# Splitting the first modulation group of a two-layer trunk: scale first, shift behind the first weights, a bias for two blocks

### Which function is being tuned?

```python
sh1, sc1, g1, sh2, sc2, g2 = jnp.split((jax.nn.silu(c) @ mod_w[l] + mod_b[l])[:, None, :], 6, axis=-1)
csh1, csc1, cg1, csh2, csc2, cg2 = jnp.split(jax.nn.silu(c_ctx) @ mod_w[l] + mod_b[l], 6)
h = modulate(rms_norm(x, norm1_g[l]), sh1, sc1)       # rms_norm(x) * (1 + sc1) + sh1
hc = modulate(rms_norm(cx, norm1_g[l]), csh1, csc1)
q, k, v, glu = jnp.split(h @ w_in, cuts, axis=-1)     # even layer; the same w_in for hc
a, gte = jnp.split(glu, 2, axis=-1)
hdn = depthwise_conv(a * jax.nn.sigmoid(gte), dw_w, dw_b)
```

### What was edited?

The first group's eight chunks of modulation weights are cut the other way: four with scale's columns for two row tiles each, then, behind the first weight block, four with shift's columns. The gain is made from scale alone, and `Hhi`, `Hlo` first hold the scaled input without shift. The first two weight blocks (gate 0 and value 0) are multiplied with it. TensorE takes three of the four shift chunks inside the first block and the fourth behind it, and in the middle of the second block it multiplies both weight blocks with the shift vectors (64 matmuls of 4 or 2 columns); the result is a bias that ScalarE adds in the sigmoid of gate 0 and VectorE adds to value 0. ScalarE and VectorE then write `Hhi` and `Hlo` once more, with shift, for the eight blocks that follow. A separate scaling pass on VectorE (`x_rms`) is gone.

```diff
-        stream = [("mod", 0, 0, k) for k in range(KD)]
+        stream = [("mod", 0, 0, k) for k in range(4)]
         for n, (_, src, col) in enumerate(blocksA):
             stream.append(("w", src, 0, KD, col, BC))
+            if n == 0:
+                stream += [("mod", 0, 0, k) for k in range(4, KD)]
...
+                    if (l, j) == (0, 0):
+                        rows_, cols_ = 2 * P * (k % 4), P * (SC1 if k < 4 else SH1)
+                        sp.dma_start(raw_block(r, 2, D), tiles(a["mod_w"][l, rows_:rows_ + 2 * P, cols_:cols_ + D]))\
+                            .then_inc(raw_loaded[r % RAW_SLOTS], 16)
+                        return
...
+            def shifted_hi():
+                for f in range(KD):
+                    if f == 0:
+                        act.wait_ge(s("shift_ready"), 1)
+                    if f < KD - 1:
+                        act.wait_ge(s("h_used"), f + 1)
+                    else:
+                        act.wait_ge(block_done, 2)
+                    for v in range(2):
+                        cols = slice(v * LAT, (v + 1) * LAT)
+                        ins = A(Hhi[:, f, cols], n_h0[:, f, cols], ACT.Identity, bias=mod[:, 0, SH1 + f, v:v + 1])
+                    ins.then_inc(s("h2_hi"), 1)
...
-                split(n + 1)
+                if n != 1:
+                    split(n + 1)
+                if n == 0:
+                    split(2)
                 lo = 2 * (n % 2)
                 if kind in ("g", "k", "q"):
                     act.wait_ge(block_done, n + 1)
-                if kind == "g":
+                if n == 0:
+                    act.wait_ge(s("bias_ready"), 1)
+                    for i in range(2):
+                        for v in range(2):
+                            cols = slice(v * LAT, (v + 1) * LAT)
+                            ins = A(sgate[:, i, cols], acc[:, i, cols], ACT.Sigmoid, bias=bias_of[:, 0, i, v:v + 1])
+                    ins.then_inc(read_act, 1)
+                    shifted_hi()
...
+            def first_scale():
+                dve.wait_ge(mod_used, 4)
+                V_.tensor_copy(modc[:, 0:256], pmod[:, 0:256]).then_inc(s("modc_ready"), 1)
+                dve.wait_ge(s("modT_done"), 1)
+                mod_half(SC1)
+                for v in range(2):
+                    step(V_.scalar_tensor_tensor(out=gain[:, 0, :, v], in0=mod[:, 0, SC1:SC1 + KD, v], scalar=1.0,
+                                                 in1=vec[:, N1G:N1G + KD], op0=ALU.add, op1=ALU.mult))
+                V_.memset(ysum[:, 0:1], 0.0).then_inc(s("mod_ready"), 1)
+            def first_shift():
+                dve.wait_ge(mod_used, KD)
+                V_.tensor_copy(modc[:, 0:256], pmod[:, 0:256]).then_inc(s("shift_copied"), 1)
+                dve.wait_ge(s("shift_T"), 1)
+                mod_half(SH1)
+                sh = mod[:, 0, SH1:SH1 + KD, :]
+                step(V_.tensor_copy(shift4[:, :, 0:2], sh))
+                V_.tensor_tensor(shift4[:, :, 2:4], sh, shift4[:, :, 0:2].bitcast(F32), ALU.subtract)\
+                    .then_inc(s("shift_ready"), 1)
+            def first_bias():
+                dve.wait_ge(s("bias_mm"), 1)
+                step(V_.tensor_copy(bias_parts[:, :, :, :], p7[:, 0:16].rearrange("p (n m c) -> p n m c", n=2, m=2)))
+                V_.tensor_tensor(bias_of[:, :, :, :], bias_parts[:, :, :, 0:2], bias_parts[:, :, :, 2:4], ALU.add)\
+                    .then_inc(s("bias_ready"), 1)
+                dve.wait_ge(s("bias_ready"), 1)
...
+            def shifted_low():
+                for f in range(KD):
+                    dve.wait_ge(s("h2_hi"), f + 1)
+                    for v in range(2):
+                        cols = slice(v * LAT, (v + 1) * LAT)
+                        ins = V_.scalar_tensor_tensor(out=Hlo[:, f, cols], in0=n_h0[:, f, cols],
+                                                      scalar=mod[:, 0, SH1 + f, v:v + 1], in1=Hhi[:, f, cols].bitcast(F32),
+                                                      op0=ALU.add, op1=ALU.subtract)
+                    ins.then_inc(s("h2_lo"), 1)
...
-            inverse_root(0, T)
-            for f in range(KD):
-                ins = scaled(f, T, x_rms[:, f, :])
-            x_scaled = step.mark(ins)
-            mod_copy(0)
-            mod_final(0)
-            step.need(x_scaled)
-            modulated(0, 0, T, x_rms[:, 0, :])
-            modulated(0, 1, T, x_rms[:, 1, :])
-            split(0)
-            for f in range(2, KD + 2, 2):
-                if f < KD:
-                    modulated(0, f, T, x_rms[:, f, :])
-                    modulated(0, f + 1, T, x_rms[:, f + 1, :])
-                dve.wait_ge(s("h_hi"), f)
-                V_.tensor_tensor(Hlo[:, f - 1, :], n_h[:, (f - 1) % 4, :], Hhi[:, f - 1, :].bitcast(F32),
-                                 ALU.subtract).then_inc(s("h_lo_dve"), 1)
+            dve.wait_ge(s("rt_ready"), 1)
+            V_.reciprocal(n_rs[:, :], n_rt[:, :]).then_inc(s("rs_ready"), 1)
+            first_scale()
+            split(0, parts=(0,))
+            dve.wait_ge(s("rs_spread"), 1)
+            def gained0(f):
+                for v in range(2):
+                    cols = slice(v * LAT, (v + 1) * LAT)
+                    ins = V_.scalar_tensor_tensor(out=n_h0[:, f, cols], in0=X[:, f, cols], scalar=gain[:, 0, f, v:v + 1],
+                                                  in1=p6[:, cols], op0=ALU.mult, op1=ALU.mult)
+                ins.then_inc(s("h_ready"), 1)
+            def low0(f):
+                dve.wait_ge(s("h_hi"), f + 1)
+                V_.tensor_tensor(Hlo[:, f, :], n_h0[:, f, :], Hhi[:, f, :].bitcast(F32), ALU.subtract)\
+                    .then_inc(s("h_lo_dve"), 1)
+            gained0(0)
+            gained0(1)
+            low0(0)
+            gained0(2)
+            low0(1)
+            split(0, parts=(1,))
+            for f in (3, 5, 7):
+                gained0(f)
+                if f + 1 < KD:
+                    gained0(f + 1)
+                low0(f)
...
+                    if n == 1:
+                        for v in range(2):
+                            cols = slice(v * LAT, (v + 1) * LAT)
+                            ins = V_.scalar_tensor_tensor(out=U[:, i, v, B_CONV // 2:B_CONV // 2 + LAT],
+                                                          in0=acc[:, lo + i, cols], scalar=bias_of[:, 1, i, v:v + 1],
+                                                          in1=sgate[:, i, cols], op0=ALU.add, op1=ALU.mult)
+                        continue
...
+                if n == 1:
+                    first_shift()
+                    first_bias()
                 split(n + 1)
+                if n == 1:
+                    shifted_low()
...
-            for m in range(3, KD):
-                mod_unit(m)
-                if m == 4:
-                    spread_roots(0, T)
+            mod_unit(3)
+            spread_roots(0, T)
...
+            def first_ready(j):
+                pe.wait_ge(s("h_lo"), j + 1)
+                if j == 4:
+                    for m in range(4, 7):
+                        mod_unit(m)
+            def shift_product(n):
+                hi, lo = split_block(n, KD)
+                for m in range(2):
+                    cols, c = slice(m * P, (m + 1) * P), 8 * n + 4 * m
+                    for j in range(KD):
+                        first = lambda: mm(p7[:, c:c + 4], hi[:, j, cols], shift4[:, j, :], start=(j == 0),
+                                           stop=(j == KD - 1), skip_group_check=True)
+                        second = lambda: mm(p7[:, c:c + 2], lo[:, j, cols], shift4[:, j, 0:2], start=False, stop=False,
+                                            skip_group_check=True)
+                        if j < KD - 1:
+                            first()
+                            second()
+                        else:
+                            second()
+                            ins = first()
+                return ins
+            def second_product(outs, hi, lo, rhs, upper):
+                for m, o in enumerate(outs):
+                    cols = slice(m * P, (m + 1) * P)
+                    for j in range(KD):
+                        if m == 0 and j == 4:
+                            upper()
+                            shift_T()
+                        if m == 1 and j == 0:
+                            pe.wait_ge(s("shift_ready"), 1)
+                            shift_product(0).then_inc(block_done, 1)
+                            shift_product(1).then_inc(s("bias_mm"), 1)
+                        xh, xl = rhs(j)
+                        mm(o, hi[:, j, cols], xh, start=(j == 0), stop=False)
+                        mm(o, hi[:, j, cols], xl, start=False, stop=False)
+                        ins = mm(o, lo[:, j, cols], xh, start=False, stop=(j == KD - 1))
+                        if m == 1 and j < KD - 1:
+                            ins.then_inc(s("h_used"), 1)
                 return ins
...
```

(90 more changed lines are left out.)

### What did one profiled run look like?

The page is one execution under the profiler, slowest core; times in us unless marked ns, Lnnn a source line. Parts: engine busy times, 40 slices in busy tenths (PEclk is TensorE's granted clock), DMA queues, the critical chain, the costliest instruction groups (busy, mean ns, idle before and its releaser), DMA issues.

```text
span 1233.8 us, 17930 instructions
## 1 busy us (share of the span) xinstructions
PE 1174.9 (95%) x7274; PEld 949.6 (77%) x7274; DVE 715.2 (58%) x1159; ACT 482.9 (39%) x720; POOL 30.2 (2%) x31
## 2 busy tenths in 40 slices
PE   4799999999999999999999999999889998999998
PEld 3477775777678888888887668988455698999998
DVE  1779997842543334333333478967978645556544
ACT  3413325652433332222222433464147645554432
POOL 0200000000000000000000000001500000000000
PEclk9799999999999999999999999999989999999999
DMA  8844436015463222433123654343216253646632
GB/s 303 299 137 164 168 134 217 2 61 192 158 205 103 85 64 90 136 103 103 64 83 126 221 159 136 103 131 127 86 35 213 92 167 110 205 128 213 205 108 97
DMA packets 122283, 170.68 MB, mean 138 GB/s; under 512 B 4797, under 2 KB 112743, under 8 KB 115943
## 3 DMA queue, kind: packets, MB, share of 16 engines
q1 hardware_dynamic: 119382, 164.99, 40.2%
q10 hardware_dynamic: 2833, 4.74, 1.4%
HBM read 168.63 MB, written 1.08 MB: 138 GB/s over the span
## 4 chain that ended last, share of the span: by engine, by line
PE 80%; DVE 14%; DMA 1%; issue 1%; ACT 1%; SPq 0%; POOL 0%; ACTq 0%; DVEq 0%
PE acc L1752 21%; PE acc L1753 21%; PE acc L1754 21%; DVE Y L1147 4%; PE pmod L1697 3%; PE acc L1769 2%; PE acc L1771 1%; PE acc L1770 1%; PE p L1667 1%; PE acc L2278 1%; PE acc L1667 1%; DVE w_lo L532 1%; PE p L2304 1%; DVE seg L1572 1%; DMA vrow<-in_od_q_g 1%
## 5 line engine op out<-in xcount | busy, mean ns | idle before, releaser
L532 DVE TENSOR_TENSOR w_lo<-raw,w_hi 128x1024 fp32r<-128x1024 f32 (+1 forms) x236 | 260.1, 1144 | 252.2 <-ACT w_hi L527 252.0
L527 ACT ACTIVATE w_hi<-raw 128x1024 fp32r<-128x1024 f32 (+1 forms) x236 | 221.5, 987 | 434.5 <-PE acc L1754 408.4
L1752 PE MATMUL acc<-Hhi,w_hi 128*128 128x512 f32 (+1 forms) x992 | 340.7, 343 | 7.0 <-POOL Hlo L603 5.8
L1753 PE MATMUL acc<-Hlo,w_hi 128*128 128x512 f32 (+1 forms) x992 | 338.4, 341 | 0.0
L1754 PE MATMUL acc<-Hhi,w_lo 128*128 128x512 f32 (+1 forms) x992 | 338.3, 341 | 0.0
L1752 PEld LDWEIGHTS acc<-Hhi,w_hi 128*128 128x128 f32 x992 | 189.5, 191 | 31.6 <-issue 9.5
L1754 PEld LDWEIGHTS acc<-Hhi,w_lo 128*128 128x128 f32 x992 | 189.5, 191 | 21.1
L1753 PEld LDWEIGHTS acc<-Hlo,w_hi 128*128 128x128 f32 x992 | 189.5, 191 | 20.6
L1752 PE MATMUL acc<-hid_hi,w_hi 128*128 128x512 f32 (+1 forms) x448 | 157.6, 352 | 0.0
L1753 PE MATMUL acc<-hid_lo,w_hi 128*128 128x512 f32 (+1 forms) x448 | 156.2, 349 | 0.0
L1754 PE MATMUL acc<-hid_hi,w_lo 128*128 128x512 f32 (+1 forms) x448 | 156.0, 348 | 0.0
(11 more groups left out here) (290 smaller groups left out, 1338.6 us busy)
## 6 DMA issues: line engine op xcount, KB each, us to landing
raw<-in_mod_w SPq DMA_DIRECT2D x48, 1024.0 KB, 5.0
raw<-in_ffn_w_in SPq DMA_DIRECT2D x44, 1024.0 KB, 5.1
raw<-in_od_w_in SPq DMA_DIRECT2D x15, 1024.0 KB, 5.3
raw<-in_ffn_w_out SPq DMA_DIRECT2D x16, 768.0 KB, 4.7
raw<-in_ev_w_in SPq DMA_DIRECT2D x10, 1024.0 KB, 8.0
raw<-in_ffn_w_out SPq DMA_DIRECT2D x16, 640.0 KB, 4.0
raw<-in_od_w_out SPq DMA_DIRECT2D x8, 1024.0 KB, 6.5
raw<-in_ev_w_out SPq DMA_DIRECT2D x8, 768.0 KB, 6.0
```

The source lines that it names most:

```text
L527: nc.scalar.activation(w_hi[:, w % 2, c0:c1], raw[:, r % RAW_SLOTS, c0:c1], ACT.Copy)\
L532: nc.vector.tensor_tensor(w_lo[:, w % 2, c0:c1], raw[:, r % RAW_SLOTS, c0:c1], w_hi[:, w % 2, c0:c1].bitcast(F32), ALU.subtract).then_inc( ...
L1752: mm(outs[m], hi[:, j, cols], xh, start=(first and j == 0), stop=False)
L1753: mm(outs[m], hi[:, j, cols], xl, start=False, stop=False)
```

### How long did it take before?

| what | before |
|---|---|
| median of three runs | 1231.79 us (1231.04 to 1232.83) |
| the profiled execution's own time | 1235.62 us |
| its span | 1233.8 us |
| TensorE busy | 1174.9 us, 95% |
| VectorE busy | 715.2 us, 58% |
| ScalarE busy | 482.9 us, 39% |
| the chain that ended last, by engine | PE 80%, DVE 14% |

### What was predicted before the run?

Two chains, TensorE's early waits and VectorE's saturated stretch to the copy of V, were taken as the bound; 7 us gained early, 7 plus half spent in block two, then 4.6 and 0.6, made VectorE 5 to 6 later: 1236.5 us, range 1230 to 1241.5.

### Faster or slower?

The kernel now needs 0.69% more time.

The changed kernel took 1240.64 us, median of 4 runs (1236.55 to 1242.03), against 1231.41 us before (4 runs, 1230.47 to 1232.83). The ratio is 1.0069, 95% interval 1.0050 to 1.0088: slower by about 9 us. The profiled executions lie closer together, 1236.55 against 1235.62 us, since the one of before has stretches at half clock near 250 us and behind 800 us that the trace of the changed kernel does not have, and the run traced for the changed kernel was the shortest of its four. So the two traces are compared up to attention, and the runs settle the rest.

The account below looks back on a forecast made before the run.

Parts of the forecast that it names:

- The early start: Before and in the first block: first product near 35 us, eleven earlier; the block ends near 52.5 us, about 7 earlier.
- The 64 narrow matmuls: In the second block: 64 more matmuls with fresh 128x128 weights, 0.11 us each, 7 us, plus half a us of transposes.
- The serial tail behind the bias: Four sigmoids 1.5 us, sixteen ScalarE activations 7.2, last VectorE Hlo tile 1; ends some 4.6 us after block two.
- The longer pass on the biased input: At VectorE's first convolution input: with the bias added, it takes 0.6 us longer.
- VectorE as the carrier: From first convolution input to copy of V: VectorE's saturated stretch starts and ends 5 to 6 us later.
- The way to the other side: Narrow matmuls at half the time, clock staying up: 3.5 and 2.5 us back, slightly earlier first product, 1229 us; faster 0.2.

### Why was the prediction right, and what it mis-sized?

**What was forecast.** Slower, 1236.5 us in a range of 1230 to 1241.5, from 1231.79: the first product would start eleven us earlier, a row of 64 narrow matmuls and the rewriting of the activations with shift would spend that, and VectorE, which has no idle time from its first convolution input to the copy of V, would carry the rest to attention. Measured: 1240.64 us, slower by 9.2 where 4.7 were forecast. The forecast's own terms add up to 5 to 6 us at the copy of V; no term takes them down to 4.7.

**The main cause.** The shift's work (the 64 narrow matmuls with the bias, and the second writing) stands ahead of VectorE's first convolution input, and costs more than the early scale half gains: 15.5 us against 5.9. With that work left out (4 narrow matmuls for 64, no second writing of the high and low parts) the kernel took 1226.09 us, 5.9 less than before; the narrow matmuls put 9.8 us on top, 1235.87, and with the second writing too it was 1241.56. The input started at 70.31 us before, at 74.25 and 76.99 in two traces of the changed kernel, and at 61.86 without the shift's work. With eight of the 124 convolution taps cut short and TensorE's work untouched, 5.5 of the 9.7 us came back: that part reaches attention over VectorE alone. The other 4 us TensorE carries as well; in that kernel it came to the copy of V 3.9 us later than in the kernel before (180.90 us in place of 176.96).

**The early start: right in direction, too small.** The first product was put near 35 us and the end of the first block near 52.5. They came at 31.86 and, with the last of the four modulation units behind it, 48.3. Four modulation chunks were multiplied by 25.1 us, the first weights were requested at 20.62, and TensorE's half-clock stretch at the first block was short: in the kernel before the clock was 0.50 from 35 to 46 us and 0.59 from 46 to 52, in the first trace of the changed one 1.00 from 35 to 52 us. Some of the lead does not come from the split into scale and shift: the table for the square root is now loaded ahead of time (1.28 us stood ahead of it before), and the first transposes began at 12.72 us, and at 12.5 to 13.0 in the traces of the six kernels made from the changed one, where they had begun at 14.14 in the one trace of before. They wait for the same transfer in both; why it came earlier is not shown.

**The 64 narrow matmuls: the term that failed.** They were put at 7 us, 0.11 us each, from a row of twenty with 16 columns. At full clock they do start 0.11 us apart. But the clock fell inside the row, 4.5 us in at one trace and 2.6 in the other, and the spacing became 0.21: the row took 9.4 and 11.1 us. The wide matmuls behind it, 0.43 us apart in place of 0.23 until the clock rose (at 68.8 us in the first trace, 71.4 in the other), made the second half of block two 8 us long in place of 5.5. That the row was the reason is shown by spreading the same 64 among 24 wide ones: in its trace the clock stayed at 1.00 up to the end of block two, and both together took 12.8 us in place of 19.2. The prediction had thought of the clock only as something that might be won back. The Trainium skill (TensorE: Matmul & The Clock Gate, the section Why this matters for your kernels) asks for no long idle gaps between bursts of matmuls, so that the clock does not fall. The trace agrees for the gaps, as the dip with a wait of 4.0 us shows; in the row of narrow matmuls TensorE shows no idle time at all and fell to 1.2 GHz all the same.

**The serial tail behind the bias: nearly right.** Sigmoids, sixteen ScalarE activations and the last low tile were put at about 10 us from the bias matmuls to the input. It was 10.5 (63.73 to 74.25): the activations took 6.50 us in place of 7.2, but a table load of 1.28 us stood between bias and sigmoid. In the kernel before, the same load ran at 55.15 us, while ScalarE waited for TensorE. The longer pass on the biased input was put at 0.6 us more; it took 1.65 in place of 1.29.

**VectorE as the carrier: right, but not alone.** The input came 3.9 us later in one trace of the changed kernel and the copy of V 4.1, in the other 6.7 and 6.8. Forecast were 5 to 6. TensorE itself was to lose only one us. It came to the copy of V 1.5 us later in one trace and 4.1 in the other, as much as it was late at the end of block two (1.5 and 4.1): the half clock in and behind the narrow row is lost on TensorE too. That the delay at the copy of V came out near the forecast is in part luck: the first block ended 4.2 us earlier than forecast, and this paid for much of the longer row (2.4 and 4.1 us over) and of the slower wide matmuls behind it (2.5 us).

**What was missing at the far end.** The longer wait for V, 4.0 us in place of 1.39, itself brought a halved clock, 0.65 from 180 to 185 us and 0.67 to 190. So a delay of 4.1 us at the copy was one of 5.6 in attention, and one of 6.8 was one of 8.3. Leaving out the second writing alone shortened the wait to 1.6 us and the clock stayed up: 3.4 us at the copy of V were worth 4.9 in attention and 5.7 in the time. With the mis-sized narrow matmuls this takes the delay in attention to 5.6 and 8.3 us; what lies between that and the 9.2 measured arises further on and is not traced to a cause.

**The way to the other side.** It asked for narrow matmuls at half the spacing and a clock that stays up. The clock was at half for only 3.3 us around the first product, where it had been for 17 us before, and the first product was earlier than assumed; the narrow matmuls started 0.11 us apart at best, and the clock was lost again in the narrow row.

### What carries over to other kernels?

Find the engine that is without idle time behind the change, and ask what its first instruction waits for; an earlier start elsewhere is worth only what reaches that point. Then look how late the next engine is by itself: here, with VectorE's stretch made shorter, attention still started 3.6 us late, because TensorE's own chain was that late too. A correction by a small product is not small when every matmul brings its own 128x128 weights: count weights, not columns. And a row of such matmuls can halve TensorE's clock for itself and for the wide matmuls behind it, so its cost is read at both clock levels, and so is that of any wait that grows.

### What did the runs show of the hardware that had not been expected?

- A row of matmuls with 128x128 weights and 2 or 4 columns starts one every 0.11 us at full clock and one every 0.21 us at half clock. The Trainium skill (TensorE: Matmul & The Clock Gate, LDWEIGHTS) gives a weight load as columns / 1.2 in ns; for 128 columns that makes an estimate of 107 ns. The trace agrees at full clock; at half clock the measured spacing is twice that, and the measurement decides.
- TensorE with no idle time in the profile can fall to half clock: 10.2 or 13.7 us at 1.2 GHz in the four traces that hold the row of 64 in one piece, none in the kernel with the 64 narrow matmuls between 24 wide ones until TensorE waited 3.4 us.
- Where in the row the clock falls differs between executions (4.5 and 2.6 us in), and made the row 1.7 us longer in one of two traces of one kernel (11.1 us in place of 9.4). The convolution input came 2.7 us later in that trace, since the row also began 1.0 us later. The changed kernel spreads over 5.5 us from run to run, and the runs with the lower mean clock are the longer ones.
